# Four half chunks of a layer's weights held in SBUF for both token blocks, with 8 row slots and 3 weight slots in place of 9 and 4

**Profiler page.** The page is one execution under the profiler, slowest core; times in us unless marked ns, Lnnn a source line. Parts: engine busy times, 40 slices in busy tenths (PEclk is TensorE's granted clock), DMA queues, the critical chain, the costliest instruction groups (busy, mean ns, idle before and its releaser), DMA issues.

```text
span 1664.0 us, 13408 instructions
## 1 busy us (share of the span) xinstructions
PE 1302.8 (78%) x3884; PEld 641.7 (39%) x3884; DVE 1151.3 (69%) x2442; ACT 594.0 (36%) x1705; POOL 619.3 (37%) x523
## 2 busy tenths in 40 slices
PE   8999986888974978797886598778798567766774
PEld 4554733434731433343562243344374122222221
DVE  2217799755698767764669866775569888866666
ACT  2313354523243324532333324452324333333332
POOL 0002334533345322343334522344234544544551
PEclk9999998998998998998898799989899978898887
DMA  7987999999999999999999999999999999999995
GB/s 276 408 331 299 379 420 412 413 421 422 412 421 422 421 421 421 421 421 421 407 421 420 421 422 421 421 381 423 422 419 417 422 421 421 421 422 422 421 422 231
DMA packets 95315, 672.41 MB, mean 404 GB/s; under 512 B 12398, under 2 KB 12426, under 8 KB 14090
## 3 DMA queue, kind: packets, MB, share of 16 engines
q0 software_dynamic: 73728, 536.90, 78.1%
q1 hardware_dynamic: 21472, 134.63, 20.0%
q10 hardware_dynamic: 42, 0.03, 0.0%
HBM read 670.48 MB, written 1.05 MB: 404 GB/s over the span
## 4 chain that ended last, share of the span: by engine, by line
DMA 42%; PE 31%; DVE 16%; issue 5%; ACT 5%; POOL 1%; DVEq 0%; POOLq 0%
DMA uv_ring<-in_peer_uv,ids 42%; PE ps L593 11%; PE ps L413 10%; DVE uv_ring L1293 6%; PE ps L549 5%; DVE h L1305 4%; PE ps L508 2%; POOL uv_ring L389 1%; ACT coef L875 1%; ACT diag L885 1%; ACT probs L803 1%; PE ps L419 1%; ACT L871 1%; PE ps L562 1%; PE ps L425 1%
## 5 line engine op out<-in xcount | busy, mean ns | idle before, releaser
L593 PE MATMUL ps<-uv_ring,diag 128*128 128x512 f32 x1488 | 780.5, 668 | 280.8 <-ACT diag L885 269.3
L389 POOL DMA_INDIRECT uv_ring<-in_peer_uv,ids x512 | 617.8, 1207 | 1016.4 <-PE ps L593 667.2
L1293 DVE SCALAR_TENSOR_TENSOR uv_ring<-xf,uv_ring 128x1024 f32<-128x1024 f32 x512 | 620.6, 1224 | 317.9 <-DMA uv_ring<-in_peer_uv,ids 310.3
L593 PEld LDWEIGHTS ps<-uv_ring,diag 128*128 128x128 f32 x1488 | 295.8, 210 | 719.0 <-ACT diag L885 373.9
L871 ACT ACTIVATE acts<-dots 128x1 f32<-128x1 f32 x512 | 103.5, 202 | 838.1 <-DVE uv_ring L1293 837.7
L413 PE MATMUL ps<-w_ring,xT 128*128 128x512 f32 (+1 forms) x576 | 252.7, 595 | 19.7 <-ACT xT L828 19.7
L1305 DVE SCALAR_TENSOR_TENSOR h<-uv_ring,coef,h 128x1024 f32<-128x1024 f32 x140 | 179.4, 1281 | 43.0 <-ACT coef L875 42.9
L413 PEld LDWEIGHTS ps<-w_ring,xT 128*128 128x128 f32 x576 | 114.5, 201 | 153.2 <-issue 129.1
L875 ACT ACTIVATE coef<-acts,gates 128x1 f32<-128x1 f32 x512 | 150.8, 295 | 16.6
L885 ACT ACTIVATE diag<-ident,coef 128x128 f32<-128x128 f32 x372 | 149.4, 402 | 13.8 <-PE ps L593 1.8
L549 PEld LDWEIGHTS ps<-xT,w_ring 128*128 128x128 f32 x1024 | 116.6, 192 | 6.6 <-issue 5.3
(11 more groups left out here) (142 smaller groups left out, 690.9 us busy)
## 6 DMA issues: line engine op xcount, KB each, us to landing
w_ring<-in_w_halves SPq DMA_DIRECT2D x112, 1024.0 KB, 10.3
uv_ring<-in_w_halves SPq DMA_DIRECT2D x8, 1024.0 KB, 9.8
uv_ring<-in_peer_uv,ids POOLq DMA_INDIRECT x512, 17.1
w_ring<-in_w_halves SPq DMA_DIRECT2D x8, 512.0 KB, 8.0
keysT<-in_keys_t SPq DMA_DIRECT2D x2, 1024.0 KB, 11.0
h<-in_x SPq DMA_DIRECT2D x2, 512.0 KB, 7.0
out_trunk<-xf SPq DMA_DIRECT2D x2, 512.0 KB, 5.1
w_spT<-in_w_spatial_t SPq DMA_DIRECT2D x2, 128.0 KB, 12.4
```

Source lines behind the costliest of these rows:

```text
L389: pool.indirect_dma_start(out=uv_ring[:, n % RING, :, :].rearrange("p t d -> p (t d)"), out_offset=None, in_=peer_uv, in_offset=bass.Indir ...
L593: mm = pe.matmul(acc[:, j * BANK:(j + 1) * BANK], diag[:, i % DIAGS, :], uv_ring[:, n % RING, 1, j * BANK:(j + 1) * BANK], start=(c == 1), ...
L1293: vec.scalar_tensor_tensor(out=row, in0=xf[n // PICKS % BLOCKS][:, :], scalar=1.0, in1=row, op0=ALU.mult, op1=ALU.mult, accum_out=dots[:, ...
```

**Timings so far.**

| what | value |
|---|---|
| median of the timed runs | 1665.63 us |
| the profiled execution: own time / span | 1665.75 us / 1664.0 us |
| TensorE busy | 1302.8 us (78%) |
| VectorE busy | 1151.3 us (69%) |
| GpSimd busy | 619.3 us (37%) |
| ScalarE busy | 594.0 us (36%) |
| moved by DMA | 672.41 MB, mean 404 GB/s |
| of it by the gathers (GpSimd's queue) | 536.90 MB |
| of it by the queue that has the weights | 134.63 MB |

**Task.**

```python
# x (1, 256, 1024) float32, DEPTH 2; per layer l
for l in range(DEPTH):
    xn = rms_norm(h, norm_mix_g[l])
    z = xn @ w_in[l]                                  # 1024 x 3840
    q, k, v, z_gmlp, g_a, g_b = jnp.split(z, SPLIT_POINTS, axis=-1)
    q, k = partial_rope(q, positions), partial_rope(k, positions)
    attn = sliding_window_attention(q, k, v, attn_sinks[l])         # 8 heads of 64, window of 2 chunks of 64
    spat = gmlp_spatial_gating(z_gmlp, gmlp_ln_g[l], gmlp_ln_b[l], w_spatial[l], b_spatial[l])
    merged = (jax.nn.sigmoid(g_a) * (attn @ w_attn_branch[l])
              + jax.nn.sigmoid(g_b) * (spat @ w_gmlp_branch[l]))
    h = h + merged @ w_out[l]
    h = h + peer(rms_norm(h, norm_ffn_g[l]), peer_w_query[l], peer_sub_keys[l], peer_u[l], peer_v[l])
return rms_norm(h, final_norm_g)

def peer(xn, w_query, sub_keys, u_tab, v_tab):
    # 8 heads: two top-16 lists over 128 keys each, then the best 16 of the 256 pairs:
    # 128 expert ids (of 16384) and softmax gates for each token
    ...
    u = jnp.take(u_tab, et, axis=0)                   # 128 rows of 1024 for each token
    h = jax.nn.gelu(jnp.einsum('td,tkd->tk', xt, u), approximate=False)
    v = jnp.take(v_tab, et, axis=0)
    return jnp.einsum('tk,tkd->td', gt * h, v)
```

**Patch.** Four half chunks of a layer (layer 0: both halves of `W_OUT0` and of `W_OUT1`; layer 1: of `GB0` and of `GB1`) get buffers of their own, `w_kept`; they are loaded once for a layer and read by both blocks. `uv_ring` has 8 slots instead of 9, and `w_ring` has 3 instead of 4. Six halves instead of eight wait in ring slots; chunk `GA1` of step 1 goes through `w_ring`, and its projection stands behind picks of step 0. The attention's probabilities lie in a ring slot (step 0) or in the two `xT` buffers; `side_scores` and `one_hot` lie in other buffers too. The mixing norm's gain is read from PSUM and not copied; gain and layer norm vectors of layer 0 come by broadcasting loads instead of through TensorE. What ScalarE does is put in the new order accordingly.

```diff
-RING = 9
+RING = 8
...
-WSLOTS = 4
+WSLOTS = 3
...
-    order += [(1, ZU), (1, ZV), (1, GA0), (1, GA1), (0, W_QRY0 + 1), (0, W_QRY0 + 2), (0, W_QRY0 + 3), (1, GB0), (1, GB1)]
+    order += [(1, ZU), (1, ZV), (1, GA0), (0, W_QRY0 + 1), (1, GA1), (0, W_QRY0 + 2), (0, W_QRY0 + 3), (1, GB0), (1, GB1)]
...
-EARLY = [2 * NUMBER[1, c] + j for c in (ZU, ZV, GA0, GA1) for j in range(2)]
-EARLY_AFTER = {(0, ZV): 0, (0, GA0): 1, (0, GA1): 2, (0, GB0): 3, (0, GB1): 4, (0, W_GMLP): 5, (0, W_ATTN): 6, (1, KV): 7}
-HALVES = [n for n in range(2 * len(ORDER)) if n not in EARLY]
+EARLY = [2 * NUMBER[1, c] + j for c in (ZU, ZV, GA0) for j in range(2)]
+EARLY_AFTER = {(0, ZV): 0, (0, GA0): 1, (0, GA1): 2, (0, GB0): 3, (0, W_GMLP): 4, (0, W_ATTN): 5}
+
+KEPT = [[(c, j) for c, j in [(W_OUT0, 0), (W_OUT0, 1), (W_OUT1, 0), (W_OUT1, 1)]],
+        [(c, j) for c, j in [(GB0, 0), (GB0, 1), (GB1, 0), (GB1, 1)]]]
+KEPT_SLOT = {2 * NUMBER[d, c] + j: i for d in range(STEPS) for i, (c, j) in enumerate(KEPT[d // BLOCKS])}
+KEPT_AFTER = {(0, ZV): (2,), (0, GA0): (3,)}
+assert not set(KEPT_SLOT) & set(EARLY)
+HALVES = [n for n in range(2 * len(ORDER)) if n not in EARLY and n not in KEPT_SLOT]
...
-        xT = [sb(f"xT{b}", [P, KT, P]) for b in range(BLOCKS)]
+        xT_both = sb("xT_both", [P, BLOCKS, KT, P])
+        xT = [xT_both[:, b, :, :] for b in range(BLOCKS)]
...
-        probs = sb("probs", [P, NH, 2, P])
-        side_scores = probs[:, :, :, :].rearrange("p h s k -> p (h s) k")
         turned = sb("turned", [P, SIDES, P])
-        attn = sb("attn", [P, NH, HD])
-        spat = sb("spat", [P, GW])
+        side_scores = turned
+        spat_attn = sb("spat_attn", [P, 2, GW])
+        spat = spat_attn[:, 0, :]
+        attn = spat_attn[:, 1, :].rearrange("p (h d) -> p h d", h=NH)
+        one_hot = spat_attn[:, :, :].rearrange("p s (j m) -> p s j m", m=TOPK)
         rt = sb("rt", [P, 4, 10, HALF])
         keysT = sb("keysT", [P, SIDES, NK])
         w_spT = sb("w_spT", [P, GG, P])
-        gain_mix = sb("gain_mix", [P, DM])
...
-        one_hot = sb("one_hot", [P, 2, R_PICKS, TOPK])
...
+        w_kept = sb("w_kept", [P, len(KEPT[0]), KT * BANK // 2])
...
-            return uv_ring[:, 1 + i, :, :].rearrange("p r (k n) -> p (r k) n", n=BANK)
+            return uv_ring[:, RING - len(EARLY) + i, :, :].rearrange("p r (k n) -> p (r k) n", n=BANK)
+
+        def probs_of(d):
+
+            buf = uv_ring[:, 0, :, :] if d == 0 else xT_both[:, :, :, :].rearrange("p b k n -> p b (k n)")
+            return buf.rearrange("p b (h s k) -> p (b h) s k", s=2, k=P)
...
+        first_gain = ps[:, 6 * BANK:8 * BANK]
+        gain_mix = ps[:, 2 * BANK:4 * BANK]
...
+            def load_kept(l, i):
+
+                c, j = KEPT[l][i]
+                if l > 0:
+                    c_old, j_old = KEPT[l - 1][i]
+                    sp.wait_ge(w_used, 2 * NUMBER[BLOCKS * l - 1, c_old] + j_old + 1)
+                width = cols_of(c) * (KT if c >= W_QRY0 else KT // 2)
+                sp.dma_start(w_kept[:, i, 0:width], w_halves[l, 2 * c + j, :, 0:width]).then_inc(kept_landed[i], 16)
...
+                    if n > 0 and ORDER[n - 1] in KEPT_AFTER:
+                        for i in KEPT_AFTER[ORDER[n - 1]]:
+                            load_kept(0, i)
...
-                        load_half(2 * n + j, d // BLOCKS, c, j)
+                        if 2 * n + j not in KEPT_SLOT:
+                            load_half(2 * n + j, d // BLOCKS, c, j)
+                        elif d == BLOCKS:
+                            load_kept(1, KEPT_SLOT[2 * n + j])
...
-            load_weights(1, 2)
+            load_half(2 * NUMBER[0, KV], 0, KV, 0)
+            load_kept(0, 0)
+            load_kept(0, 1)
             load_layer(0)
+            sp.dma_start(ln_g[:, :], gmlp_ln_g[0, :].partition_broadcast(P)).then_inc(vectors_in, 16)
+            sp.dma_start(ln_b[:, :], gmlp_ln_b[0, :].partition_broadcast(P)).then_inc(vectors_in, 16)
+            sp.dma_start(gain_ffn[:, :], norm_ffn_g[0, :].partition_broadcast(P)).then_inc(vectors_in, 16)
...
+            load_half(2 * NUMBER[0, KV] + 1, 0, KV, 1)
...
-                if 1 <= n < RING:
-                    pool.wait_ge(w_used, EARLY[n - 1] + 1)
+                if RING - len(EARLY) <= n < RING:
+                    pool.wait_ge(w_used, EARLY[n - RING + len(EARLY)] + 1)
...
+                if n in KEPT_SLOT:
+                    i = KEPT_SLOT[n]
+                    pe.wait_ge(kept_landed[i], 16 * (d // BLOCKS + 1))
+                    return w_kept[:, i, 0:(KT if c >= W_QRY0 else KT // 2) * cols].rearrange("p (k n) -> p k n", n=cols)
...
-            pe.wait_ge(gains_taken, 1)
-            spread_gains(2 * VEC_ROWS, 6)
...
-            pe.wait_ge(gains_taken, 2)
-            spread_gains(VEC_ROWS, 6)
...
-            project_in(1, (ZU, ZV, GA0, GA1))
+            project_in(1, (ZU, ZV, GA0))
             v_picks(0, 0, 8)
             query(0, 1)
+            v_picks(0, 8, 10)
             sides(0, 1)
-            v_picks(0, 8, 14)
+            v_picks(0, 10, 12)
+            project_in(1, (GA1,))
+            v_picks(0, 12, 16)
             query(0, 2)
-            v_picks(0, 14, 18)
+            v_picks(0, 16, 20)
             sides(0, 2)
             query(0, 3)
-            v_picks(0, 18, 24)
+            v_picks(0, 20, 24)
...
+                    pe.wait_ge(qry_ready, ROUTES * (d + 1))
+                    spread_gains(LAYER_ROWS, 2)
...
-            take_gain(1, 6, gain_mix)
...
+                        vec.wait_ge(vectors_in, 16 * 3)
...
-            norm_end(h[0], xf[0], gain_mix, xm_ready)
+            vec.wait_ge(gains_ps, 1)
...
+            picks(0, 0, 8)
             layer_norm_begin(1)
-            picks(0, 0, 3)
+            picks(0, 8, 11)
             layer_norm_end(1)
-            picks(0, 3, 8)
-            route_among(0, 1, 0, 8, 1)
-            picks(0, 17, 18)
-            route_among(0, 2, 0, 18, 1)
-            picks(0, 27, 28)
+            picks(0, 11, 12)
+            route_among(0, 1, 0, 12, 1)
+            route_among(0, 2, 0, 21, 1)
+            picks(0, 30, 31)
```

More of the change, by code:

```diff
@@ L142, in cols_of, with build @@
     return BANK if c < W_QRY0 else BANK // 2
-def build(nc, x, positions, gain_rows, w_halves, keys_t, attn_sinks, w_spatial_t, b_spatial, peer_uv, out):
+def build(nc, x, positions, gain_rows, norm_ffn_g, gmlp_ln_g, gmlp_ln_b, w_halves, keys_t, attn_sinks, w_spatial_t, b_spatial, peer_uv, out):
     with ExitStack() as ctx:
@@ L239, in build @@
         gains_ps = sem("gains_ps")
+        vectors_in = sem("vectors_in")
         gains_taken = sem("gains_taken")
@@ L243, in build @@
         early_landed = [sem(f"early_landed{j}") for j in range(len(EARLY))]
+        kept_landed = [sem(f"kept_landed{i}") for i in range(len(KEPT[0]))]
         w_used = sem("w_used")
@@ L485, in probs_transposes @@
                 pe.wait_ge(att_exp, d + 1)
-                dst = att_psum(b)
+                dst, probs = att_psum(b), probs_of(d)
                 for hh in range(NH):
@@ L655, in _ @@
                     if d == 2:
-                        pe.wait_ge(gains_taken, 6)
+                        pe.wait_ge(gains_taken, 2)
                     project_in(d, (Q,))
@@ L719, in _ @@
                     v_picks(e, 110, 114)
-                    pe.wait_ge(gains_taken, 4)
-                    spread_gains(LAYER_ROWS + 2 * VEC_ROWS, 2)
+                    pe.wait_ge(gains_taken, 1)
+                    spread_gains(LAYER_ROWS + 2 * VEC_ROWS, 4)
                     v_picks(e, 114, PICKS)
@@ L800, in exps @@
                 act.activation(att_m[:, 1, :], att_m[:, 1, :], ACT.Exp)
+                probs = probs_of(d)
                 for hh in range(NH):
@@ L890, in _ @@
             root()
-            take_gain(1, 6, gain_mix)
             take_xm(0)
             root()
-            take_ln(2, 6)
             act.wait_ge(rope_args, 1)
@@ L913, in _ @@
             take_mergedT(0)
-            take_gain(3, 6, gain_ffn)
             root()
@@ L921, in _ @@
             gate_exps(0, 0)
-            take_gates(1, (GA0, GA1))
-            gelus(0, 0, 2)
+            gelus(0, 0, 4)
+            take_gates(1, (GA0,))
+            gelus(0, 4, 6)
+            take_query(0, 1)
+            gelus(0, 6, 8)
             root()
-            gelus(0, 2, 4)
-            take_query(0, 1)
+            gelus(0, 8, 10)
             take_sides(0, 1)
-            gelus(0, 4, 12)
+            gelus(0, 10, 12)
+            take_gates(1, (GA1,))
+            gelus(0, 12, 14)
             take_query(0, 2)
-            gelus(0, 12, 14)
+            gelus(0, 14, 18)
             gate_exps(0, 1)
-            gelus(0, 14, 16)
             take_sides(0, 2)
             take_query(0, 3)
-            gelus(0, 16, 22)
+            gelus(0, 18, 22)
             take_sides(0, 3)
             take_gates(1, (GB0,))
-            gelus(0, 22, 24)
+            gelus(0, 22, 26)
             gate_exps(0, 2)
-            gelus(0, 24, 28)
```

(37 more changed lines are left out.)

**Predicted.** Transfers were taken to bound the kernel from about 208 us on. 1665.6 - 19.9 (kept halves) + 5.0 (GA1) - 2 (start) + 3 (smaller rings) = about 1652 us, range 1640 to 1668 us.

**Outcome.** About level: a run takes 0.22% less time than it did.

| | before | changed |
|---|---|---|
| median of 20 runs each, in us | 1666.75 (1664.74 to 1667.76) | 1662.6 (1658.46 to 1668.07) |
| ratio, with its 95% interval | | 0.9978 (0.9969 to 0.9986) |
| profiled execution: own time / span | 1665.75 / 1664.0 | 1665.4 / 1663.6 |

The change is worth 4.15 us by the medians, where 13.6 us were forecast. The changed kernel also varies more, over 9.6 us in its 20 runs against 3.0 us. The profiled execution of the changed kernel took 2.8 us more than its median, so its trace is read here for where time goes, and the medians for how much.

A forecast was written before the change was run, and what follows sets the result against it.

The forecast's parts named there:

- the rest of the rewriting: GA1 of step 1, loaded in the busy stretch, costs up to 5.0 us; the start gets 2 us shorter in all.
- the smaller rings: Eight row slots and three weight slots: DMA stays full but for bursts in VectorE's routing, taken as 3 us.
- the kept halves: Four halves of 1024 KB in steps 1 and 3 each no longer loaded: 8.39 MB, 19.9 us saved.
- Bytes taken out there are time taken out: From about 208 us on DMA is busy throughout, so removed bytes save time at 421 GB/s, 19.9 us.
- The steady turnover: Gathers without dense work: eight row slots turn over in 20 us, some 14.6 us of it flight; over five gathers queued.
- The start and GA1: Start 2 us shorter in all; GA1 of step 1 loaded in the busy stretch, up to 5.0 us more.
- The spreading of gains: At the start, TensorE's spreading of gains leaves the chain, where it took 3.71 and 1.92 us.
- The strongest way to the other side: Smaller rings leave DMA idle: 410 GB/s over the saturated 1400 us costs 38 us, about 1688 us; slower by over 0.2%: 0.13.

**Why four microseconds, and not fourteen.**

The main cause: keeping four half chunks of a layer takes 8.39 MB off DMA, which was to bring 19.9 us, and brings 4.4 us. The loads that were saved are what kept DMA full while the gathers waited for row slots; without them DMA runs dry there. The differences of the medians to the kernel before, in runs with parts of the change, give the sum:

| part | forecast, us | measured, us | from |
|---|---|---|---|
| the rest of the rewriting: gains, start, GA1 behind picks | +3 | -6.2 | none kept, 9 row and 4 weight slots: 1660.16 against 1666.38 |
| two kept halves with the rings whole | -10 | -5.0 | two kept, 9 and 4: 1654.31 against 1665.51, less the 6.2 |
| eight row slots and three weight slots | +3 | +6.5 | two kept, 8 and 3: 1660.8 against 1654.31 |
| the third and fourth kept half, with the smaller rings | -10 | +0.6 | the change, 4.15 under before, against two kept, 4.7 under |
| sum | -14 | -4.15 | |

The 95% intervals of these runs leave each part uncertain by some 2 to 4 us (an estimate from the intervals of the ratios); the 4.4 us for the kept halves are far from 19.9 all the same. The forecast was faster, and faster it is, but by less than a third of what was forecast. All the terms were mis-sized: the kept halves far too high, the smaller rings too low, and the rest of the rewriting with the wrong sign.

**"Bytes taken out there are time taken out": the step that failed.** The 8.39 MB were priced at the full 421 GB/s, 19.9 us (10 for each two halves in the table). Measured they bring 5.0 - 0.6 = 4.4 us. The rate was right: it is 421 to 422 GB/s in the steady stretches of both kernels. The Trainium skill says in "HBM Reference", Specifications (TRN2), that a core streaming alone measures about 425 GB/s, bounded by its DMA engines; the trace agrees, with 421. What failed is that a mean over long windows says that DMA is full, and not what keeps it full. While TensorE runs the projections with `W_OUT` for step 1 and the work right behind them, GpSimd waits 5.90 and 8.80 us for a row slot in the kernel before; the gathers alone could not fill DMA there. The weight loads did, seven from 368.6 us on. With `W_OUT` kept, no weight slot is freed in that time, no load goes out from 360 to 410.7 us, and the rate falls to 295, 371 and 193 GB/s in three windows of 6 us that had moved 419 to 426. Most of what layer 0 saved comes back as this gap: 8.9 us of transfers are missing from 380 to 420 us, where 10.0 us were saved (an estimate at 421 GB/s).

That the kept halves open such a gap by themselves is shown with nine row slots and four weight slots: from 390 to 420 us DMA moves 419 to 424 GB/s with nothing kept, and 365 to 406 GB/s with two halves kept, while GpSimd waits equally long for row slots. How much of the 8.9 us the smaller rings add is not separated. For the third and fourth half the runs show it in the total: 4.19 MB less, 0.6 us more, within the uncertainty of both runs. In layer 1 the change lacks less, 3.1 us from 530 to 750 us and 4.1 us from 1000 to 1290 us against the kernel before; which waits stand behind that was not followed.

The profiled executions, one of each kernel, show where it lost (that of the change took 2.8 us more than its median). Over the first 208 us one GB/s is 0.5 us, over the 1392 us behind them 3.3 us, so the last column is good to a few us only:

| kept halves, row slots, weight slots | GB/s, 0 to 208 us | GB/s, 208 to 1600 us |
|---|---|---|
| the kernel before (0, 9, 4) | 339 | 419 |
| rewritten: 0, 9, 4 | 356 | 419 |
| 2, 9, 4 | 349 | 418 |
| 2, 8, 4 | 352 | 416 |
| 2, 9, 3 | 342 | 419 |
| 2, 8, 3 | 346 | 416 |
| 4, 8, 3, loads of layer 0 later | 340 | 414 |
| the change (4, 8, 3) | 332 | 413 |

Kept halves lower both columns: what they save is given back in part at the start, in part in the dips.

**The smaller rings**, priced at 3 us, cost 6.5 us together. By the medians it is 2.4 us for the row slot alone and 2.8 us for the weight slot alone; neither is clear of the uncertainty by itself. The steady turnover was right: a gather is in flight for 14.3 us, where 14.6 were forecast, and DMA stays full without dense work, at 422 GB/s from 1400 to 1600 us. The price shows where TensorE holds all the row slots: in one window of 6 us with the same work on TensorE, DMA moved 418 GB/s with nine and four slots, and 229 GB/s with eight and three.

**The start and GA1**, priced at +3 us together, came out at -6.2 us with nothing kept and the rings whole. The loads of GA1 were to cost 5.0 us in a full stretch, but between 150 and 180 us DMA had moved 303 to 342 GB/s in the kernel before; with GA1 loaded and projected among the picks it moved 419 to 423 GB/s there. That is 7.0 us of transfers at 421 GB/s, against 2.5 us for the 1.05 MB that the broadcasts add (an estimate), and so most of the gain. The spreading of gains left the chain as forecast: the projections begin 3.2 us earlier in the changed kernel. With nothing kept the first gather starts at 131.8 instead of 135.3 us. These are read from the traces; only their sum with the other small parts, 6.2 us, was timed.

**The kept loads at the start** were not in the forecast, which had up to 2.5 us there for the broadcasts alone. In the profiled executions the first gather starts at 131.8 us with none kept, at 134.2 to 137.0 us with two, and at 141.8 us with four: the kept halves of layer 0 are in the queue ahead of halves that the projections need. With these loads put later it started at 137.4 us, but the median was no better (0.9983 of before, 0.9974 to 0.9993, against 0.9978), so this late start by itself is not what sets the median of the change. Where a typical execution loses again what the start gained stays open, as each kernel has one trace; so does why the change varies over 9.6 us when the kernel before varies over 3.0.

**The strongest way to the other side** was that the smaller rings leave DMA at 410 GB/s over the saturated 1400 us, for 38 us. (With that in place of the 3 us for the rings, the forecast's terms give 1687 us, where it says 1688.) It came in part: from 208 to 1600 us the changed kernel moved 413 GB/s, the kernel before 419, which is about 20 us (an estimate). The rings are the smaller part of it: with them whole DMA moved 419 GB/s with none kept and 418 with two, with the smaller rings 416 with two and 413 with four. And it came in dips; between them the changed kernel moved 421 to 422 GB/s, as from 208 to 250 and from 1400 to 1600 us.

**What to carry to other kernels.**

When DMA is full, ask in each stretch which of its sources could send more, and which buffers that source needs: a load that is removed is worth its time only if another one can be moved into its place. Buffers for reuse that are taken from prefetch rings pay twice, once in the rings and once in the slots that reused data no longer frees; here two kept halves with whole rings (1654.31 us, 0.9932 of the kernel before) beat four with one slot less in each (1662.6 us, 0.9978). A rewriting with several parts is worth timing by parts: here the part that was written off as a cost gave 6.2 us, more than the 4.4 us of the part that was meant to gain.

**What the runs showed of the hardware.**

After a stretch in which TensorE was busy for 4.87 and 3.80 of 6 us, the last of it waiting 2.82 us for weights, it was granted the clock at 0.50, its 1.2 GHz level, in the next 6 us, and 16 matmuls took 10.17 us instead of 7.03: a late load cost twice. Gathers of 8 KB rows with weight loads beside them held 419 GB/s in one core from 750 to 1000 us with nine row slots and 421 GB/s with eight; without weight loads, from 1400 to 1600 us, it was 422 GB/s with either.
